# A convolution mixer with its gate computed for the own tokens alone, and three weight slabs multiplied unsplit

### What does this kernel compute?

```python
def short_conv_mixer(x, w_in, conv_w, w_out):
    s = x.shape[1]
    gate_b, gate_c, z = jnp.split(x @ w_in, 3, axis=-1)
    zp = jnp.pad(gate_c * z, ((0, 0), (CONV_WIDTH - 1, 0), (0, 0)))   # CONV_WIDTH = 3
    y = conv_w[0] * zp[:, 0:s]
    for t in range(1, CONV_WIDTH):
        y = y + conv_w[t] * zp[:, t:t + s]
    return (gate_b * y) @ w_out

# one layer
x = layer_norm(ALPHA * x + 0.5 * swiglu(x, ...))
x = layer_norm(ALPHA * x + mixer(x))            # layer 1: short_conv_mixer
x = layer_norm(ALPHA * x + 0.5 * swiglu(x, ...))
x = x + (p[i] @ ple_w_proj[i]) * sigmoid(x @ ple_w_gate[i])
```

### What was edited?

The gate b is computed for the 64 own tokens alone, from a packed operand (high and low parts of x side by side, 128 columns), in two passes in place of three. Two copies on ScalarE build the packed operand. The result has the products of the high part in rows 0 to 63 and those of the low part in rows 64 to 127, and they are added when the gate is turned: the turn multiplies by two stacked identities. Slabs 3, 5 and 7 (the second slab of the first z, of the second c and of the second z) are no longer split: TensorE multiplies x and the slab as they are loaded, as fp32, in one product per 128 rows of weights. The ring of high parts counts only the slabs that are still split.

```diff
+    DIRECT = {FIRST["conv_in", 1] + i for i in (3, 5, 7)}
+    SPLIT = [n for n in range(N_SLABS) if n not in DIRECT]
+    PARTS = [sum(m <= n for m in SPLIT) for n in range(N_SLABS)]
+
+    def ring(n):
+
+        return (PARTS[n] - 1) % RING
...
+        stacked = rot_tmp[:, 0:OWN // ROT, :].rearrange("p a b -> p (a b)")
...
 # ScalarE (VectorE's split_to leaves the same slabs out)
             def split_to(last):
 
                 for n in range(done[0], min(last + 1, N_SLABS)):
+                    done[0] = n + 1
+                    if n in DIRECT:
+                        continue
...
+                def pack_own():
+
+                    for h, steps in enumerate(HALF_STEPS):
+                        act.wait_ge(x_hi_ready["M"][h], steps * X_OF[1, 0])
+                        act.wait_ge(x_lo_ready["M"][h], steps * X_OF[1, 0])
+                    for i, part in enumerate((x_hi, x_lo)):
+                        nc.scalar.activation(x_hi[:, :, i * OWN:(i + 1) * OWN], part[:, :, EARLY + HALO:WIN],
+                                             ACT.Copy).then_inc(own_packed, 1)
...
                 split_to(n0 + 3)
                 copy_out(conv_c, 0, 0, n0 + 1, c_ready)
+                pack_own()
                 split_to(n0 + 7)
                 copy_out(conv_c, 1, 3, n0 + 5, c_ready)
                 turned_product(0)
                 split_to(n0 + 11)
                 turned_product(1)
-                copy_out(conv_b, 0, 5, n0 + 9, b_ready)
+                copy_out(conv_b, 0, 5, n0 + 9, b_ready, P)
                 split_to(out + 1)
                 high(0)
-                copy_out(conv_b, 1, 6, n0 + 11, b_ready)
+                copy_out(conv_b, 1, 6, n0 + 11, b_ready, P)
...
 # VectorE
-                    y = conv_y[:, k, :]
+                    y = conv_y[:, k, HALO:MAIN]
                     dve.wait_ge(b_turned, h + 1)
-                    nc.vector.scalar_tensor_tensor(out=y, in0=y, scalar=MIX_SCALE, in1=tiles((0, 1)[h], PER, MAIN),
+                    nc.vector.scalar_tensor_tensor(out=y, in0=y, scalar=MIX_SCALE, in1=tiles((0, 1)[h], PER, OWN),
                                                    op0=ALU.mult, op1=ALU.mult).then_inc(conv_ready, 1)
...
                 split_to(n0 + 5)
+                nc.vector.tensor_tensor(stacked, ident[:, 0:OWN], ident[:, OWN:P], ALU.add).then_inc(stacked_ready, 1)
                 gated(0)
...
 # TensorE
+            def direct_slab(n, s, b):
+
+                pe.wait_ge(loaded[SLOT[n]], 16 * SLOT_LOAD[n])
+                for kk in range(PER):
+                    k = s * PER + kk
+                    last = nc.tensor.matmul(bank[b][0:MAIN, :], cols(x, k, "M"), raw[SLOT[n]][:, kk * HALF:(kk + 1) * HALF],
+                                            start=k == 0, stop=k == DT - 1)
+                return last
+
             def x_job(n, banks, refresh=None, between=None):
 
                 for s in range(QUADS):
-                    x_slab(n + s, s, banks, "M", HALF, refresh).then_inc(slab_used, 1)
+                    if n + s in DIRECT:
+                        last = direct_slab(n + s, s, banks["M"])
+                    else:
+                        last = x_slab(n + s, s, banks, "M", HALF, refresh)
+                    last.then_inc(slab_used, 1)
...
                 def turn_b(h):
+                    pe.wait_ge(stacked_ready, 1)
                     pe.wait_ge(b_ready, h + 1)
                     for k in range(PER):
                         d = h * PER + k
-                        last = turn(bank[(0, 1)[h]][:, k * m:(k + 1) * m], conv_b[0:m, d * P:(d + 1) * P], m)
+                        last = nc.tensor.matmul(bank[(0, 1)[h]][:, k * OWN:(k + 1) * OWN], conv_b[:, d * P:(d + 1) * P],
+                                                stacked, start=True, stop=True)
                     last.then_inc(b_turned, 1)
...
                 x_job(n0 + 6, {"M": 4})
-                x_job(n0 + 8, {"M": 5}, between=lambda: turn_cz(1))
-                x_job(n0 + 10, {"M": 6}, between=lambda: turn_b(0))
+                pe.wait_ge(own_packed, 2)
+                packed_x_slab(n0 + 8, 0, 5)
+                turn_cz(1)
+                packed_x_slab(n0 + 9, 1, 5)
+                packed_x_slab(n0 + 10, 0, 6)
+                turn_b(0)
+                packed_x_slab(n0 + 11, 1, 6)
```

More of the change, by code:

```diff
@@ L280, in build_program @@
         c_ready, cz_ready, cz_turned, czT_ready = (sem(n) for n in ("c_ready", "cz_ready", "cz_turned", "czT_ready"))
+        own_packed, stacked_ready = sem("own_packed"), sem("stacked_ready")
         b_ready, b_turned, conv_ready, conv_hi, conv_lo = (sem(n) for n in ("b_ready", "b_turned", "conv_ready",
@@ L455, in split_to @@
                 for n in range(done[0], min(last + 1, N_SLABS)):
+                    done[0] = n + 1
+                    if n in DIRECT:
+                        continue
                     act.wait_ge(loaded[SLOT[n]], 16 * SLOT_LOAD[n])
[L458 to L462, removed]
+                    if PARTS[n] > RING:
+                        act.wait_ge(slab_used, SPLIT[PARTS[n] - 1 - RING] + 1)
+                    nc.scalar.activation(w_hi[:, ring(n), :], raw[SLOT[n]][:, :], ACT.Copy).then_inc(hi_ready, 1)
             def warm(func):
@@ L708, in conv_mixer, with copy_out @@
                 n0, out = FIRST["conv_in", 1], FIRST["mix_out", 1]
-                def copy_out(dst, h, b, last, signal):
+                def copy_out(dst, h, b, last, signal, rows=MAIN):
                     act.wait_ge(slab_used, last + 1)
-                    nc.scalar.activation(dst[0:MAIN, h * HALF:(h + 1) * HALF], bank[b][0:MAIN, :],
+                    nc.scalar.activation(dst[0:rows, h * HALF:(h + 1) * HALF], bank[b][0:rows, :],
                                          ACT.Copy).then_inc(signal, 1)
+                def pack_own():
[5 more added lines that the diff above has]
+                                             ACT.Copy).then_inc(own_packed, 1)
                 def turned_product(h):
@@ L777, in split_to @@
                 for n in range(done[0], min(last + 1, N_SLABS)):
-                    dve.wait_ge(hi_ready, n + 1)
-                    s = n % RING
+                    done[0] = n + 1
+                    if n in DIRECT:
+                        continue
+                    dve.wait_ge(hi_ready, PARTS[n])
+                    s = ring(n)
                     nc.vector.tensor_tensor(w_lo[SLOT[n]][:, :], raw[SLOT[n]][:, :], w_hi[:, s, :].bitcast(F32),
                                             ALU.subtract).then_inc(lo_ready, 1)
-                    done[0] = n + 1
             def low(dst, whole, high, signal):
@@ L1147, in gate_out @@
                     k = slice(h * PER, (h + 1) * PER)
-                    y = conv_y[:, k, :]
+                    y = conv_y[:, k, HALO:MAIN]
                     dve.wait_ge(b_turned, h + 1)
-                    nc.vector.scalar_tensor_tensor(out=y, in0=y, scalar=MIX_SCALE, in1=tiles((0, 1)[h], PER, MAIN),
+                    nc.vector.scalar_tensor_tensor(out=y, in0=y, scalar=MIX_SCALE, in1=tiles((0, 1)[h], PER, OWN),
                                                    op0=ALU.mult, op1=ALU.mult).then_inc(conv_ready, 1)
                     dve.wait_ge(conv_hi, h + 1)
-                    low(pack_lo[:, k, :], y[:, :, HALO:MAIN], pack_hi[:, k, :], conv_lo)
+                    low(pack_lo[:, k, :], y, pack_hi[:, k, :], conv_lo)
                 split_to(n0 + 5)
+                nc.vector.tensor_tensor(stacked, ident[:, 0:OWN], ident[:, OWN:P], ALU.add).then_inc(stacked_ready, 1)
                 gated(0)
@@ L1197, in three_passes @@
             def three_passes(out, a_hi, a_lo, n, c, start, stop):
-                nc.tensor.matmul(out, a_hi, w_hi[:, n % RING, c], start=start, stop=False)
+                nc.tensor.matmul(out, a_hi, w_hi[:, ring(n), c], start=start, stop=False)
                 nc.tensor.matmul(out, a_hi, w_lo[SLOT[n]][:, c], start=False, stop=False)
-                return nc.tensor.matmul(out, a_lo, w_hi[:, n % RING, c], start=False, stop=stop)
+                return nc.tensor.matmul(out, a_lo, w_hi[:, ring(n), c], start=False, stop=stop)
             def x_slab(n, s, banks, g, width=HALF, refresh=None):
                 per = SLAB // width
-                pe.wait_ge(lo_ready, n + 1)
+                pe.wait_ge(lo_ready, PARTS[n])
                 for kk in range(per):
@@ L1262, in weights_high @@
                 def weights_high():
-                    return nc.tensor.matmul(out[:, :], packed, w_hi[:, n % RING, c], start=start, stop=stop)
+                    return nc.tensor.matmul(out[:, :], packed, w_hi[:, ring(n), c], start=start, stop=stop)
                 def weights_low():
@@ L1359, in first_down @@
                         pe.wait_ge(wide_lo, k + 1)
-                    nc.tensor.matmul(out[:, 0:2 * WIN], w_hi[:, n % RING, c], first_o[:, k, :, :].rearrange("p s t -> p (s t)"),
```

(1 more changed line is left out.)

### What does the profiler show before the change?

The page is one execution under the profiler, slowest core; times in us unless marked ns, Lnnn a source line. Parts: engine busy times, 40 slices in busy tenths (PEclk is TensorE's granted clock), DMA queues, the critical chain, the costliest instruction groups (busy, mean ns, idle before and its releaser), DMA issues.

```text
span 615.7 us, 7987 instructions; the slowest of 8 cores (609.4 to 615.7 us)
## 1 busy us (share of the span) xinstructions
PE 575.8 (94%) x3137; PEld 426.1 (69%) x3137; DVE 495.6 (80%) x531; ACT 422.9 (69%) x489; POOL 7.0 (1%) x14
## 2 busy tenths in 40 slices
PE   2899999999999989999999899999999989788996
PEld 2899999999988757556656556656575575455663
DVE  3578876765568878889888899889779989899895
ACT  4666656652458766777875877777757579799874
POOL 1001000000000010000000000000000000000000
PEclk9999999999999999999999999999999999799999
DMA  8999999756669554999999999999999999999940
GB/s 215 328 287 307 332 338 330 269 211 220 227 229 327 204 210 153 331 322 329 345 337 342 314 327 344 337 338 340 310 334 343 337 345 330 313 341 340 333 162 17
DMA packets 27974, 180.10 MB, mean 292 GB/s; under 512 B 4893, under 2 KB 5215, under 8 KB 6561
## 3 DMA queue, kind: packets, MB, share of 16 engines
q1 hardware_dynamic: 27937, 179.59, 87.4%
HBM read 179.31 MB, written 0.26 MB: 292 GB/s over the span
## 4 chain that ended last, share of the span: by engine, by line
PE 68%; DVE 19%; ACT 7%; DMA 3%; issue 2%; SPq 1%; DVEq 0%; ACTq 0%
DVE w_lo L780 14%; PE bank L1199 13%; PE bank L1201 13%; PE bank L1200 13%; PE bank L1398 9%; PE bank L1360 5%; ACT w_hi L461 5%; PE bank L1400 4%; PE bank L1467 3%; DMA raw<-weights 3%; PE bank L1362 2%; PE bank L1318 2%; PE bank L1266 1%; PE bank L1263 1%; ACT L466 1%
## 5 line engine op out<-in xcount | busy, mean ns | idle before, releaser
L780 DVE TENSOR_TENSOR w_lo<-raw,w_hi 128x2048 fp32r<-128x2048 f32 x167 | 377.7, 2287 | 38.8 <-ACT w_hi L461 38.0
L461 ACT ACTIVATE w_hi<-raw 128x2048 fp32r<-128x2048 f32 x167 | 314.0, 1908 | 13.7 <-PE bank L1201 9.0
L1398 PE MATMUL bank<-x_parts,w_hi 128*128 128x388 f32 x352 | 106.4, 371 | 13.6 <-DVE w_lo L785 11.5
L1199 PE MATMUL bank<-w_hi,x_parts 128*66 128x512 f32 (+3 forms) x288 | 112.4, 390 | 0.9 <-DVE w_lo L780 0.9
L1201 PE MATMUL bank<-w_hi,x_parts 128*66 128x512 f32 (+3 forms) x288 | 111.7, 388 | 0.0
L1200 PE MATMUL bank<-w_lo,x_parts 128*66 128x512 f32 (+3 forms) x288 | 111.6, 388 | 0.0
L1400 PE MATMUL bank<-x_parts,w_lo 128*128 128x194 f32 x352 | 90.4, 257 | 0.0
L1398 PEld LDWEIGHTS bank<-x_parts,w_hi 128*128 128x128 f32 x352 | 67.8, 193 | 15.2 <-issue 10.9
L1400 PEld LDWEIGHTS bank<-x_parts,w_lo 128*128 128x128 f32 x352 | 68.8, 195 | 0.0
L1199 PEld LDWEIGHTS bank<-w_hi,x_parts 128*66 128x66 f32 (+1 forms) x288 | 40.4, 140 | 25.4 <-DVE w_lo L780 2.1
L1201 PEld LDWEIGHTS bank<-w_hi,x_parts 128*66 128x66 f32 (+1 forms) x288 | 40.0, 139 | 25.2
(11 more groups left out here) (181 smaller groups left out, 557.9 us busy)
## 6 DMA issues: line engine op xcount, KB each, us to landing
raw<-weights SPq DMA_DIRECT2D x167, 1024.0 KB, 16.3
raw<-weights SPq DMA_DIRECT2D x4, 256.0 KB, 8.4
raw<-weights SPq DMA_DIRECT2D x2, 512.0 KB, 10.2
x<-xT SPq DMA_DIRECT2D x2, 388.0 KB, 6.3
sgu_gain<-sgu_gb SPq DMA_DIRECT2D x1, 512.0 KB
spatial_E<-sgu_wT SPq DMA_DIRECT2D x1, 264.0 KB
outT<-x SPq DMA_DIRECT2D x2, 128.0 KB, 2.0
spatial_M<-sgu_wT SPq DMA_DIRECT2D x1, 136.1 KB
```

Source lines behind the costliest of these rows:

```text
L461: nc.scalar.activation(w_hi[:, n % RING, :], raw[SLOT[n]][:, :], ACT.Copy).then_inc(hi_ready, 1)
L780: nc.vector.tensor_tensor(w_lo[SLOT[n]][:, :], raw[SLOT[n]][:, :], w_hi[:, s, :].bitcast(F32), ALU.subtract).then_inc(lo_ready, 1)
L1199: nc.tensor.matmul(out, a_hi, w_hi[:, n % RING, c], start=start, stop=False)
L1398: nc.tensor.matmul(bank[b][:, 0:2 * WIN], w_hi[:, f % RING, c], x_parts[:, k, :, :].rearrange("p s t -> p (s t)"), start=(k == 0), stop=False)
```

### How long did it take before?

| | |
|---|---|
| time, median of 3 runs | 640.14 us (615.86 to 672.59) |
| profiled execution, its time | 617.51 us |
| its span on the slowest core | 615.7 us |
| PE (TensorE matmul) busy | 575.8 us, 94% |
| DVE (VectorE) busy | 495.6 us, 80% |
| ACT (ScalarE) busy | 422.9 us, 69% |
| chain that ended last | PE 68%, DVE 19%, ACT 7%, DMA 3% |
| DMA | 292 GB/s over the span |

### Faster or slower?

The kernel needs nearly the same time, 0.32% more.

The changed kernel took 617.85 us (median of 20 runs, 616.03 us at the lowest) beside 615.85 us for the kernel before (20 runs): 2.0 us more, a ratio of 1.0032 with a 95% interval of 1.0021 to 1.0043. Each median is over all runs named, while a ratio leaves out those in which cores of one die ran at a lower clock, as in two of the three runs behind the 640.14 us shown ahead. So the change is slower by a third of a per cent, small but clear of the noise.

What follows compares the result with a forecast made beforehand. In the convolution stage TensorE bounds up to the second gating's release, then VectorE for 24.3 us. The profiled 617.51 us plus 1 to 2.5 us, mainly three unsplit slabs (about 2 us), gave 619 us, between 613 and 626.

Steps and rivals of the forecast that it cites:

- No change that matters: Whole kernel: 617.51 us of the profiled execution plus 1 to 2.5 us; within 2% given 0.89.
- sum of 1 to 2.5 us: Convolution stage: about 2 us later at the second gating's release, plus a few tenths possible from the packing copies.
- The absolute 619 us: Whole kernel: the predicted time, 619 us, between 613 and 626.
- An unsplit product costs 0.65 us a slab more: TensorE ahead of the second gating: unsplit fp32 slab 3.45 us against 2.8, about 2 us over three slabs.
- Neither saving is on the path: Convolution stage: 6.9 us of VectorE splits saved ahead of the release, about 3.7 us of TensorE passes behind; neither shortens it.
- The 24.3 us behind the release stay: VectorE after the second gating's release: its almost unbroken 24.3 us of work stay as they were.
- The packing copies may add a few tenths: ScalarE: two packing copies, some 0.6 us each, hold up slab 4's split and may add a few tenths.
- The folding turn costs what it replaces: Turning the gate: the folding turn was taken to cost the same as the turn before, adding nothing.
- the 3.7 forecast: TensorE behind the release: a third of its passes over four slabs, 8 to 11, saved, about 3.7 us.
- A slower end by a lower clock for TensorE between the shorter gate slabs: Second half of stage and norm: some 12 us of products take twice as long, about 630 us; slower by over 2% 0.06.

### Why the mechanism held, and the forecast of no change did not

The main cause is shown: the three unsplit slabs cost TensorE 2.0 us ahead of the second gating. That gating is VectorE's product of c and z for the second half of the channels; it waits until TensorE has done slab 7, and TensorE has no gap before it (24.79 us busy of 24.79). From the stage's first product to this release it took 22.76 us before and 24.78 after, and the stage as a whole 1.73 us more. With the unsplit slabs alone the kernel took 618.82 us, 1.0033 times the kernel before; with the packed gate alone 616.59 us, 1.0000 times. The changed kernel stands at 1.0032.

- "No change that matters": this step failed. The time lies within the stated range of 613 to 626 us, but the change moved it, and none was forecast. The forecast had sized the cost at the release rightly, at 2 us, and then put its own sum of 1 to 2.5 us at nothing, without a row that says how far the times of one kernel scatter. The change measured 2.0 us, a ratio of 1.0032 with an interval of 1.0021 to 1.0043: slower, by little but clearly. The sum should have been read as slower by a third of a per cent.
- The absolute 619 us is 1.15 too high. Its start, one profiled execution of 617.51 us, lies 1.66 above the median of the kernel before (615.85), and the 1.5 us added to it are 0.5 short of the 2.0 measured; the two errors partly cancel, which is luck.
- "An unsplit product costs 0.65 us a slab more": right. The release moved by 2.02 us, 0.67 us a slab. The Trainium skill, page "FP8 and Floating Point Precision", section "TensorE Precision Notes", gives true FP32 four passes through the array. The trace agrees: 3.43 us for the four products of a slab is 0.86 us each, 3.7 times the 0.23 us between two passes of the split form. So the "one product" replaced three passes by nearly four.
- "Neither saving is on the path": right. VectorE's work ahead of the gating fell by 6.4 us and its idle time there rose to 10.9 us; TensorE's work behind the gating fell by 2.4 us and that stretch, up to the norm, by 0.27. That the order of the programs hid the saving is shown as well: with the splits of slabs 9 and 10 moved ahead of the gating on VectorE, and the rounding on ScalarE with them, the changed kernel took 612.96 us, and the stretch behind the gating 20.21 us in place of 24.04.
- "The 24.3 us behind the release stay": nearly. They became 24.03, mostly because a wait of 0.17 us of VectorE for ScalarE fell away.
- "The packing copies may add a few tenths": they did so only without the unsplit slabs (0.55 us at the release with the packed gate alone). In the whole change they cost nothing there: 24.78 us with them, 24.79 without.
- "The folding turn costs what it replaces": wrong. Four blocks took TensorE 0.80 us from start to start where the turn before took 0.21. So the packed gate took 2.4 us off TensorE behind the gating and not the 3.7 forecast. TensorE had that time to spare, so it did not show.
- "A slower end by a lower clock for TensorE between the shorter gate slabs" did not come in the changed kernel: the granted clock is 1.00 in both stretches and behind them up to 520 us. It came with the splits moved ahead of the gating and no unsplit slabs, where TensorE stood idle for 3.6 us (619.13 us).

Open: with the splits moved ahead of the gating the changed kernel took 3.2 (medians) to 4.1 us (ratio) less than the kernel before, and only 2.1 of that lie in the stage. In the profiled executions the slowest cores differ by 4.4 us (615.7 and 611.3): beside the 2.1, the slowest core came to the stage's first product 1.6 us earlier (451.78 for 453.42) and needed 0.7 us less behind the stage (114.5 for 115.2). The eight cores come to that product up to 4.2 us apart in the kernel before (449.19 to 453.42), and the program ahead of it is the same in both. Why the slowest core lagged less there was not tried.

### What carries over to other kernels?

Freeing an engine ahead of a wait pays nothing as long as the wait ends when it did: find the wait that releases the critical stretch and ask on which side of it the saved instructions stand. Work taken off one engine and put on the one that sets the release is paid at full price, however idle the first becomes; the freed time comes back only when the in-order program puts later work into the gap. And an order that fits one load does not fit another: moving the splits ahead of the gating shortened the stage by 3.8 us with the unsplit slabs (48.80 to 44.99) and lengthened it by 1.5 without them (47.35 to 48.81), which made that kernel 3.0 us slower than the one before. Last, a sum of 2 us is a forecast of 2 us: ask how far runs of the same kernel scatter before calling it no change.

### What did the runs show of the hardware?

With the splits moved ahead of the second gating and every slab split, TensorE's granted clock fell although the stage around it was full. The windows of that run, slowest core (length, busy us of PE, PEld, DVE, ACT, POOL, granted clock, DMA share, GB/s):

```profile
476.00:477.00 1.00, 0.94 (x5) 0.36 (x3) 0.93 (x3) 1.00 (x1) 0.00 (x0) 1.00 0.96 336
478.00:479.00 1.00, 0.00 (x0) 0.00 (x0) 1.00 (x1) 0.94 (x1) 0.00 (x0) 1.00 0.85 311
479.00:480.00 1.00, 0.00 (x0) 0.00 (x0) 1.00 (x2) 0.00 (x0) 0.00 (x0) 0.63 0.98 344
482.00:484.00 2.00, 2.00 (x6) 1.34 (x5) 2.00 (x2) 0.00 (x0) 0.00 (x0) 0.50 1.03 340
486.00:487.00 1.00, 1.00 (x5) 0.69 (x4) 0.00 (x0) 1.00 (x1) 0.00 (x0) 0.96 1.00 352
```

TensorE had no product from about 477 to 480.5; the clock went from 1.00 to 0.50 while it still waited, and came back at 486, after some 5.5 us of products at 0.43 us each in place of 0.23. Twelve products cost 2.4 us more that way, so the stall of 3.6 us cost TensorE more than itself; how much of it reached the kernel's time was not separated. The Trainium skill, page "TensorE: Matmul & The Clock Gate", section "What's actually happening", names these two levels, 1.2 and 2.4 GHz, and says that activity releases the throttle; the trace agrees.

The eight cores had the same stall and not the same clock: from 476 to 490 us its mean was 0.76 on two of them, the slowest among these, and 0.88 on the other six. On core 3 products ran again from 480.83 at 0.23 us each, still at 1.00, and the clock fell about 1.4 us after that:

```profile
481.00:482.00 1.00, 1.00 (x8) 0.78 (x8) 1.00 (x1) 0.39 (x1) 0.00 (x0) 1.00 0.95 336
483.00:485.00 2.00, 2.00 (x6) 1.32 (x6) 2.00 (x1) 1.21 (x2) 0.00 (x0) 0.50 0.97 340
```

So the clock can fall after the stall is over. In the changed kernel, whose TensorE waited 0.6 to 1.5 us at a time behind the gating, the clock stayed at 1.00.
